# Squares of x summed as columns on TensorE, x normalised between the modulation tiles, and the first two blocks run together

### What does this kernel compute?

```python
def rmsnorm(x, g):
    y = x * lax.rsqrt(jnp.mean(x * x, axis=-1, keepdims=True) + EPS)
    return y * g

# one layer; mod = silu(c) @ w_ada + b_ada
sh1, sc1, g1, sh2, sc2, g2 = jnp.split(mod[:, None, :], 6, axis=-1)
h = rmsnorm(x, n1) * (1 + sc1) + sh1
u = h @ w_in                                  # 1024 x 7168
u_hy, u_fn, u_rx, u_ry, u_g = jnp.split(u, SPLITS, axis=-1)
kf = hyena_filters(L, fw1, fb1, fw2, fb2, fw3, ffreq)   # a small MLP with sin, then a DFT
y_a = hyena_branch(u_hy, hcw, hcb, kf, hbias) @ w_a
y_b = fnet_branch(u_fn) @ w_b
...                                           # RG-LRU scans give y_c
x = x + g1 * ((ga * y_a + gb * y_b + gc * y_c) @ w_o)
h = rmsnorm(x, n2) * (1 + sc2) + sh2          # SwiGLU FFN, residual, final norm
```

### Which lines change?

The load of x moves behind c_row and the first four modulation tiles, and that of vec behind x. The sum of squares no longer goes through VectorE: the squares of a tile are eight weight matrices for products with two columns of ones, so the sums come out with tokens on partitions. The root and the reciprocal are taken of 8 columns instead of 1024; eight products of ones with a diagonal matrix put 1/rms back on all partitions as a row in PSUM. x is multiplied by that row between modulation products 5 and 6. h is then a multiplication and an addition in one operation on VectorE, and ScalarE only copies it. Blocks 0 and 1 run in one loop over the tiles of h.

```diff
@@ -334,8 +334,9 @@
 def first_half():
 
     blocks = BLOCKS
-    s = [("rms", 0)]
-    between = {1: [("rstd", 0)], 2: [("rstd", 1)], 4: [("f0s", 0), ("f1", 0)]}
+    s = [("xsq", k) for k in range(3)] + [("f0s", 0)]
+    between = {0: [("xsq", 3), ("xsq", 4)], 1: [("xsq", 5), ("xsq", 6)], 2: [("xsq", 7)], 3: [("f1", 0), ("rms", 0)],
+               4: [("spread", 0)], 5: [("xhat", 0)]}
     for j in range(MOD_FIRST):
         s += [("ada", j)] + between.get(j, [])
     s += [("h", 0), ("f1s", 0), ("w3", 0)]
@@ -449,8 +450,6 @@
             small += [("f", 1, 0), ("f", 1, 1)]
         if kind == "taps":
             small += [("taps", i, j) for j in taps_part(rest[0])]
-        if kind == "rms":
-            small += [("rms", 0), ("rms", 1)]
         if kind in ("ss", "rmsh"):
             small.append((kind, i))
         if kind == "K":
@@ -534,14 +533,15 @@
         shift0 = sb(st, "shift0", [P, KD])
         f_w1, f_w2 = sb(st, "f_w1", [FILT_EMB, P]), sb(st, "f_w2", [FILT_HID, P])
         f_vec, f_bias = sb(st, "f_vec", [P, 3]), sb(st, "f_bias", [P, 2])
+        rms_col = sb(st, "rms_col", [P, NL])
         w_hi = [sb(st, f"w_hi{s}", [P, D], F32R) for s in range(2)]
         w_lo = [sb(st, f"w_lo{s}", [P, D], F32R) for s in range(2)]
         u_out = [sb(st, f"u_out{s}", [P, L]) for s in range(U_OUT)]
         st.close()
 
         xsq = [temps1[:, 4 * s:4 * s + 4, :].rearrange("p a b -> p (a b)") for s in range(2)]
-        xsq_sum = temps1[:, 8:12, :].rearrange("p a b -> p (a b)")
-        rstd = ab1[:, 8:12, :].rearrange("p a b -> p (a b)")
+        rms_diag = temps1[:, 8:12, :].rearrange("p a b -> p (a b)").rearrange("p (j c) -> p j c", j=NL)
+        rms_ident = ab1[:, 15, 0:P]
 
         feats = taps[0:FILT_EMB, 0, 0:4, :].rearrange("p a b -> p (a b)")
         arg = taps[:, 0, 4:8, :].rearrange("p a b -> p (a b)")
@@ -600,6 +600,7 @@
         banks = ctx.enter_context(nc.psum_tensor("ps", [P, 8 * BANK], F32))
         ps = [banks[:, BANK * b:BANK * (b + 1)] for b in range(8)]
         small_order, wide_order, a_order, b_order = ring_orders()
+        rms_row, rms_sums = banks[:, 0:2 * BANK], ps[2]
         SMALL = Ring(sem, "small", ps[4:8], small_order)
         WIDE = Ring(sem, "wide", [banks[:, 0:2 * BANK], banks[:, 2 * BANK:4 * BANK]], wide_order)
         A = Ring(sem, "a", ps[0:4], a_order)
@@ -627,7 +628,8 @@
         taps_made, tapsq_made, tapsum_made = sem("taps_made"), sem("tapsq_made"), sem("tapsum_made")
         kinv_made, bf_made = sem("kinv_made"), sem("bf_made")
         z_made, w3_summed, w3_high = sem("z_made"), sem("w3_summed"), sem("w3_high")
-        xsq_made, xsq_used, xsq_summed = sem("xsq_made"), sem("xsq_used"), sem("xsq_summed")
+        xsq_made, xsq_used, rms_made = sem("xsq_made"), sem("xsq_used"), sem("rms_made")
+        rms_ident_in, diag_made, row_made = sem("rms_ident_in"), sem("diag_made"), sem("row_made")
         ada_used, mod_made = sem("ada_used"), sem("mod_made")
         hx_made, hi_made, lo_made = sem("hx_made"), sem("hi_made"), sem("lo_made")
         h_own_made = sem("h_own_made")
@@ -702,9 +704,11 @@
             sp.dma_start(f_w1[:], dr["f_w1"]).then_inc(filt_in, 16)
             sp.dma_start(f_w2[:], dr["f_w2"]).then_inc(filt_in, 16)
             sp.dma_start(f_vec[:], dr["f_vec"]).then_inc(filt_in, 16)
+            sp.dma_start(c_row[:], dr["c_row"]).then_inc(c_in, 16)
+            stream_to(TILE["ada", 3] + 1)
             for k in range(KD):
                 sp.dma_start(x_in[:, k, :], dr["x"][k]).then_inc(x_loaded[k], 16)
-            sp.dma_start(c_row[:], dr["c_row"]).then_inc(c_in, 16)
+            sp.dma_start(rms_ident, dr["ident"]).then_inc(rms_ident_in, 16)
             sp.dma_start(vec[:], dr["vec"]).then_inc(vec_in, 16)
             stream_to(TILE["split", 0] + 1)
             stream_to(TILE["split", 1] + 1)
@@ -880,6 +884,12 @@
                 mm(out, w_pair[0], x_pair[1], start=False, stop=False)
                 return mm(out, w_pair[1], x_pair[0], start=False, stop=last)
 
+            def block_tiles(i, k):
+                s = SPLITS_OF["blk", i][0] % 2
+                cols = slice(k * P, (k + 1) * P)
+                out, x = WIDE.place(("blk", i)), [[h[:, k, BANK * t:BANK * (t + 1)] for h in (h_hi, h_lo)] for t in range(2)]
+                return [out[:, BANK * t:BANK * (t + 1)] for t in range(2)], (w_hi[s][:, cols], w_lo[s][:, cols]), x
+
             for kind, i, *rest in PH1:
                 if kind == "f1":
                     pe.wait_ge(sin_ready, 1)
@@ -901,13 +911,21 @@
                         mm(SMALL.place(u), h2_hi[:, j * P:(j + 1) * P], w, start=True, stop=False)
                         mm(SMALL.place(u), h2_lo[:, j * P:(j + 1) * P], w[0:FILT_HID], start=False,
                            stop=True).then_inc(SMALL.done_sem(u), 1)
-                if kind == "rms":
-                    pe.wait_ge(consts_set, 2)
-                    pe.wait_ge(xsq_summed, 1)
-                    for t in range(2):
-                        SMALL.open(pe, ("rms", t))
-                        mm(SMALL.place(("rms", t)), ones[:], xsq_sum[:, BANK * t:BANK * (t + 1)], start=True,
-                           stop=True).then_inc(SMALL.done_sem(("rms", t)), 1)
+                if kind == "xsq":
+                    if i == 0:
+                        pe.wait_ge(consts_set, 2)
+                    pe.wait_ge(xsq_made, i + 1)
+                    for j in range(NL):
+                        ins = mm(rms_sums[:, 2 * j:2 * j + 2], xsq[i % 2][:, j * P:(j + 1) * P],
+                                 ones[:, 0:2], start=i == 0 and j == 0, stop=i == KD - 1 and j == NL - 1,
+                                 skip_group_check=True)
+                    ins.then_inc(xsq_used, 1)
+                if kind == "spread":
+
+                    pe.wait_ge(diag_made, 1)
+                    for j in range(NL):
+                        ins = mm(rms_row[:, j * P:(j + 1) * P], ones[:], rms_diag[:, j, :], start=True, stop=True)
+                    ins.then_inc(row_made, 1)
                 if kind == "rmsh":
                     SMALL.open(pe, ("rmsh", 0))
                     pe.wait_ge(xsq_made, KD + 1)
@@ -944,19 +962,34 @@
                                 ins = mm(out, fwd[:, f, w, :], ab1[:, DFT_ROWS[f"{name}{f}"], :], start=m == 0,
                                          stop=m == len(terms) - 1)
                         ins.then_inc(SMALL.done_sem(u), 1)
-                if kind == "blk":
+                if (kind, i) == ("blk", 0):
+
+                    for n in range(2):
+                        WIDE.open(pe, ("blk", n))
+                    for k in range(KD):
+                        pe.wait_ge(hi_made, k + 1)
+                        for n in range(2):
+                            pe.wait_ge(whi_made, n + 1)
+                            out, w, x = block_tiles(n, k)
+                            for t in range(2):
+                                mm(out[t], w[0], x[t][0], start=k == 0, stop=False)
+                        pe.wait_ge(lo_made, k + 1)
+                        for n in range(2):
+                            pe.wait_ge(wlo_made, n + 1)
+                            out, w, x = block_tiles(n, k)
+                            for t in range(2):
+                                mm(out[t], w[0], x[t][1], start=False, stop=False)
+                                ins = mm(out[t], w[1], x[t][0], start=False, stop=k == KD - 1)
+                            if k == KD - 1:
+                                ins.then_inc(WIDE.done_sem(("blk", n)), 1)
+                if kind == "blk" and i >= 2:
                     u = ("blk", i)
-                    s = SPLITS_OF[u][0]
                     WIDE.open(pe, u)
-                    pe.wait_ge(wlo_made, s + 1)
-                    w = (w_hi[s % 2], w_lo[s % 2])
+                    pe.wait_ge(wlo_made, SPLITS_OF[u][0] + 1)
                     for k in range(KD):
-                        if i == 0:
-                            pe.wait_ge(lo_made, k + 1)
+                        out, w, x = block_tiles(i, k)
                         for t in range(2):
-                            x = [h[:, k, BANK * t:BANK * (t + 1)] for h in (h_hi, h_lo)]
-                            ins = split_product(WIDE.place(u)[:, BANK * t:BANK * (t + 1)],
-                                                [part[:, k * P:(k + 1) * P] for part in w], x, k == 0, k == KD - 1)
+                            ins = split_product(out[t], w, x[t], k == 0, k == KD - 1)
                     ins.then_inc(WIDE.done_sem(u), 1)
                 if kind == "fn":
 
@@ -1138,6 +1171,8 @@
 
             act.wait_ge(filt_in, 16 * 4)
             take_filter(0)
+            act.wait_ge(c_in, 16)
+            fn(c_row[:], c_row[:], ACT.Silu).then_inc(csilu_set, 1)
 
             def split_high(s):
 
@@ -1172,27 +1207,22 @@
                     fn(h2_hi[:], h2f, ACT.Copy).then_inc(sin_ready, 1)
                 if kind == "sp" and i < 2:
                     softplus_part(i)
```

(65 more changed lines are left out.)

### Where does the old version spend its time?

One profiled execution on the slowest core, in us unless ns is written; L12 is line 12 of the kernel. 1 busy time (PEld: TensorE's weight loads), 2 busy tenths in 40 slices (PEclk: granted clock), 3 DMA queues, 4 the chain that ended last, 5 costly groups with the idle time before them and its releaser, 6 DMA issues.

```text
span 1039.2 us, 11595 instructions; the slowest of 8 cores (1017.1 to 1039.2 us)
## 1 busy us (share of the span) xinstructions
PE 940.1 (90%) x4380; PEld 799.5 (77%) x4380; DVE 629.3 (61%) x1052; ACT 299.0 (29%) x378; POOL 188.9 (18%) x209
## 2 busy tenths in 40 slices
PE   2138899999999899978999999999999989999995
PEld 0026677798977788857698786977779989999995
DVE  4888897997978975457499797896434120000002
ACT  5135112322232221235447152543660010000001
POOL 0000010111011011013622728416540000000000
PEclk9569788888889888878888888888888888888887
DMA  8691243562445337498155322382225545556661
GB/s 263 199 310 53 72 147 102 158 207 103 177 136 173 128 107 207 138 264 266 51 162 178 126 80 80 128 280 70 78 79 166 197 140 189 184 184 195 189 196 53
DMA packets 50365, 161.43 MB, mean 155 GB/s; under 512 B 6051, under 2 KB 10740, under 8 KB 49414
## 3 DMA queue, kind: packets, MB, share of 16 engines
q1 hardware_dynamic: 44454, 140.77, 43.0%
q0 software_dynamic: 5856, 19.93, 5.1%
HBM read 140.04 MB, written 20.63 MB: 155 GB/s over the span
## 4 chain that ended last, share of the span: by engine, by line
PE 64%; DVE 21%; DMA 6%; issue 4%; ACT 2%; POOL 2%; SPq 1%; DVEq 0%; ACTq 0%; POOLq 0%
PE ps L984 25%; PE ps L1108 6%; PE ps L879 6%; PE ps L881 6%; PE ps L880 6%; PE ps L944 5%; DMA raw<-in_weights 3%; PE ps L1054 2%; PE ps L1021 2%; DVE temps L1537 1%; DVE raw L1464 1%; DVE t_b L1607 1%; DVE temps L1538 1%; PE ps L1044 1%; PE ps L902 1%
## 5 line engine op out<-in xcount | busy, mean ns | idle before, releaser
L879 PE MATMUL ps<-h_hi,w_hi 128*128 128x512 f32 x256 | 110.5, 431 | 23.9 <-DVE h_lo L1476 23.9
L984 PE MATMUL ps<-h,raw 128*128 128x171 f32 x704 | 126.5, 348 | 2.8 <-DVE h L1640 2.8
L984 PEld LDWEIGHTS ps<-h,raw 128*128 128x128 f32 x704 | 123.6, 221 | 3.2 <-issue 3.0
L1655 DVE TENSOR_TENSOR acts<-acts,ps 128x171 f32<-128x171 f32 x22 | 7.3, 332 | 166.4 <-PE ps L984 166.4
L881 PE MATMUL ps<-h_hi,w_lo 128*128 128x512 f32 x256 | 107.7, 421 | 0.0
L880 PE MATMUL ps<-h_lo,w_hi 128*128 128x512 f32 x256 | 107.5, 420 | 0.0
L984 PEld LDWEIGHTS ps<-h_own,raw 128*128 128x128 f32 x576 | 100.0, 219 | 5.0 <-DMA raw<-in_weights 3.5
L984 PE MATMUL ps<-h_own,raw 128*128 128x171 f32 (+1 forms) x576 | 100.8, 345 | 3.2 <-DMA raw<-in_weights 3.2
L879 PEld LDWEIGHTS ps<-h_hi,w_hi 128*128 128x128 f32 x256 | 52.8, 206 | 40.3 <-issue 23.4
L831 POOL DMA_DIRECT2D scratch_u_s<-u_out x16 | 9.0, 560 | 328.3 <-DVE u_out L1518 328.3
L1054 PE MATMUL ps<-xr,r_mats 128*128 128x512 f32 x128 | 67.6, 691 | 0.0
(11 more groups left out here) (218 smaller groups left out, 1665.0 us busy)
## 6 DMA issues: line engine op xcount, KB each, us to landing
raw<-in_weights SPq DMA_DIRECT2D x194, 512.0 KB, 4.5
k_in<-scratch_k_s SPq DMA_DIRECT2D x36, 256.0 KB, 4.9
scratch_u_s<-u_out POOLq DMA_DIRECT2D x16, 512.0 KB, 3.6
scratch_k_s<-kst POOLq DMA_DIRECT2D x32, 256.0 KB, 7.4
x_in<-in_x SPq DMA_DIRECT2D x8, 512.0 KB, 9.4
u_in<-scratch_u_s SPq DMA_DIRECT2D x8, 512.0 KB, 5.3
xr<-scratch_u_s SPq DMA_DIRECT2D x8, 512.0 KB, 4.6
decay<-in_decay SPq DMA_DIRECT2D x2, 1024.0 KB, 13.1
```

The lines of the kernel that those rows point to most:

```text
L879: mm(out, w_pair[0], x_pair[0], start=first, stop=False)
L984: ins = mm(ring.place(u)[:, 0:width], w_at(k), x_at(k), start=k == 0, stop=k == count - 1)
```

### What were the times without the change?

| what | number |
|---|---|
| median of 3 runs | 1042.66 us (1041.66 to 1044.59) |
| the profiled execution | 1040.98 us, span of its slowest core 1039.2 us |
| PE busy | 940.1 us, 90% of the span |
| PEld busy (weight loads, beside PE) | 799.5 us, 77% |
| DVE (VectorE) busy | 629.3 us, 61% |
| ACT (ScalarE) busy | 299.0 us, 29% |
| loads of weights | 194 of 512 KB, median 4.5 us from issue to landing |
| 46.0 to 60.3 us | DMA share 0.92, 279 GB/s; PE busy 0.05 us |
| 160 to 290 us | PE busy 129.92 of 130.00 us |

### Faster or slower?

The kernel now needs 2.4% more time.

The changed kernel takes 1064.37 us (median of 10 runs, 1060.43 to 1085.96), the kernel before 1042.64 us beside it: a ratio of 1.0238 with a 95% interval of 1.0163 to 1.0314 that lies wholly above 1. In some executions of every kernel the cores of a die are granted a lower clock; the ratios leave these out, and where too few others were left only medians are given. The profiled execution took 1064.14 us; its slowest core is core 2, with a span of 1062.3 us.

A forecast was written before the change was run, and what follows sets the result against it. Bound until 60 us by modulation products and their loads, then by VectorE to 99.11 us, then one long TensorE stretch. With h 11 to 24 us later, less 4 us for its loop, it predicted 1054 us, range 1041 to 1066.

The forecast's parts named there:

- which path counts: First stage to 99.11 us: VectorE, making h, then the filter's Sin and w3, frees the first block's buffer; shifts reach the end.
- the paired blocks: Blocks 0 and 1 in one loop: fill TensorE's holes, but VectorE ends later there anyway, so worth nothing by themselves.
- the shorter h loop: VectorE's h loop: two operations of 1.28 us become about 0.7 and 1.2 us, some 4 us saved over eight tiles.
- the price of the sums: 64 two-column products on TensorE: eight per tile of x cost 2.2 to 3.8 us, 18 to 31 us in all.
- The slow case of the forecast: Sums at the slow clock: 31 us, ending at 47 us, with h starting near 85 us instead of 61.19.
- the fast case: Sums at the fast clock: 18 us, ending at 37 us, with h starting near 72 us instead of 61.19.
- The fast price: TensorE's sums priced from four like products already in the kernel: eight weight loads in 1.12 us at clock 0.86.
- the start of the sums: Sums on TensorE begin from about 16 us on, since x comes behind c_row and four tiles.
- what stands behind the sums: After the sums: about 10 us to the root and spreading, some 10 us of 1/rms products, about 15 us of modulation products.
- The way to faster: Small products pipeline better, sums end near 29 us, h starts at about its old time: 1038 us; faster given 0.15.

### Why the prediction had the direction right and half the size

**The main cause.** Summing the squares of x as columns put 64 small products on TensorE, in 128 passes that took 27.4 us (19.1 to 46.5 us on the slowest core). VectorE takes its work in order, and in its list the reciprocal of the rms stood ahead of twelve of the sixteen modulation products, and the products of x with it ahead of ten. So VectorE waited for 20.1 us, the ring of four tiles filled, and from 40 to 51 us nothing was loaded. h began at 83.0 us instead of 60.6 us in the mean of the cores, its shorter loop gave back 3.9 us, and block 0's buffer was freed at 117.1 us instead of 98.5 us. Behind that TensorE is busy nearly all the time (906.2 of 944.3 us on the slowest core, 900.2 of 940.1 us before), so these 18.6 us reach the end: 1064.37 us against 1042.64 us, 21.7 us more. The 3 us beyond the shift are not explained. With the norm moved behind the modulation products the buffer was freed at 104.1 us; with the squares added on VectorE and eight products left, at 106.1 us; with both, at 101.0 us. The kernel with both took 1017.86 to 1027.28 us, among the fastest runs of the kernel before beside it (1023.75, 1026.34 and 1027.16 us). Long sums and the place of what waits for them in VectorE's order make the loss together: either one removed gives back 11 to 13 of the 18.6 us, both 16.1 us.

**Right: which path counts.** The prediction said that VectorE's chain (modulation, h, the filter's Sin and w3, then the first taps) sets the end of the first stage. On the slowest core VectorE is idle for about 5 us between the start of h and the taps (34.4 us), nearly all of it in waits for ScalarE, and 18.6 us of shift at the taps stand beside 21.7 us in the time.

**Right: the paired blocks are worth nothing by themselves.** In the changed kernel TensorE ended the pair near 114.2 us on the slowest core, and the taps began there at 118.0 us. With the two blocks in turn again, TensorE ended near 115.6 us and the taps began 0.5 us later in the mean of the cores; that kernel stood at 1.0230 of the kernel before beside it, with the pair it was 1.0238, each within 0.8%.

**Right: the shorter h loop.** Some 4 us were forecast; from the start of h to the taps 38.0 us became 34.1 us.

**Wrong: the price of the sums, and with it the largest part of the missing time.** The prediction gave 18 us for the sums at the faster clock and 31 us at the slower, laid h between 72 and 85 us, and put its likeliest time, 1054 us, between the two. There was no middle: the sums took 27.4 us, at the slow pace from the first pass to the last. 1054 us is 11.3 us above the kernel before; with the 4 us of the loop this stands for an h some 15.3 us later, near 76.5 us, and with the 35 us laid for the steps between, for sums that end near 41.5 us. They ended at 46.5 us, and h began at 83.6 us. From the span of the slowest core before to that of the changed kernel (1039.2 and 1062.3 us) it is 23.1 us, 11.8 us more than forecast: 5.0 us from the end of the sums, 2.1 us from the steps between them and h, 0.5 us from the h loop and the work behind it, and 4.2 us behind the taps, where the prediction had nothing and the runs show no cause.

The slow case of the forecast, an h 24 us later less 4 us, gives 1063 us, near the measured time, but in part by luck. Its 31 us come from five weight loads in 1.19 us, which count the last load in full. A load of the sums lasts 0.33 us and the next one starts after 0.214 us; (1.19 - 0.33) / 4 is 0.215 us, the pace that was measured. The sums also began 3 us later than laid, and the terms add up to 82 us for h, not 85 us (16 + 31 + 10 + 10 + 15); those of the fast case end the sums at 34 us, not 37 us. These errors and the 4.2 us behind the taps largely cancel.

The trace before spoke for the slow case. Its products of the filter's second layer ran at 42 us, in a stretch whose granted clock was 0.50, the lower of the two levels (1.2 of 2.4 GHz), and those of the first layer at 7 us took as long. What it did not show is whether a long run of small products would bring the higher level. Both lines of the timeline before, and that stretch:

```profile
6.79 3.77 PE L876 MATMUL ps<-taps,f_w 17*128 17x512 f32 x4 [6.79 <-DMA f_vec<-in_f_vec]
...
42.27 3.78 PE L889 MATMUL ps<-taps,f_w 64*128 64x512 f32 x4 [15.13 <-ACT taps L1166]
```

```profile
42.00:47.00 5.00, 3.78 (x4) 1.17 (x4) 4.60 (x9) 1.77 (x3) 0.00 (x0) 0.50 0.57 177
```

The fast price, 0.14 us per pass, came from a place in the middle of a long dense stretch at a clock of 0.86. A price must be taken at the clock of the place where the work will stand. The Trainium skill, "TensorE: Matmul & The Clock Gate", Part 1, says that the default state is throttled and that activity releases the throttle; that the engine is slow at first agrees with the 3.77 us of these first products. The release is not seen in the sums, and there the measurement decides: the second layer's products right behind 27.4 us of passes without a pause took 3.77 us again.

**Wrong by little: the start of the sums.** They were laid at about 16 us and began at 19.06 us on the slowest core, since the first tile of x landed at 17.86 us. With the four modulation tiles loaded behind x the sums began 3.3 us earlier and the taps 2.5 us earlier, so up to the taps the load order is a small part of the loss. The ratio of that kernel was 1.0152 (1.0092 to 1.0211), lower than the 2.5 us explain, though the interval overlaps that of the changed kernel; what more the load order is worth stays open.

**Nearly right: what stands behind the sums.** Forecast were 10 us to the products of x with 1/rms, 10 us for these and 15 us for the ten modulation products left; measured on the slowest core were 11.5 us (46.5 to 58.0), 9.1 us and 16.6 us to the start of h (67.0 to 83.6). The 15 us came from an even pace of 1.5 us, and that was not seen: four products found their tiles in the ring and took 4.7 us, the six behind them waited for loads and took 11.0 us, 1.8 us each.

VectorE stood at the reciprocal for 20.1 us while the next four tiles were loaded into the ring. The Trainium skill, "TensorE: Matmul & The Clock Gate", Part 1, "Architectural detail: the array is 16× 32×32, not 1× 128×128", calls the queues of ScalarE and VectorE strict FIFO, and this wait agrees.

**The way to faster did not happen.** It needed sums that end with the last tile of x near 29 us. They ended 17 us later; ScalarE, which squares the tiles, waited 2.36 us for TensorE before each of the last ones.

### What carries over to other kernels?

Work taken from a busy engine is priced on the engine that gets it, by rows of that engine in the same stretch and at the same clock: an addition of 1.35 us per tile on VectorE (seven in 9.46 us) became 3.4 us per tile on TensorE (eight in 27.44 us), which looked idle. The seven additions in the kernel before:

```profile
13.63 9.46 DVE L1450 TENSOR_TENSOR temps<-temps 128x1024 f32<-128x1024 f32 x7 [0.25 <-ACT temps L1181]
```

And where an engine works in order, a step that waits for a long chain goes behind the work that empties a ring of buffers, or the loads stop as well: here the place of that step alone was worth 13.0 of 18.6 us at the taps.

### What did the runs show of the hardware?

A TensorE pass of a product with 128x128 f32 weights took 0.214 us with two columns and 0.215 us with 64 (27.44 and 27.54 us for 128 passes), so here 64 columns cost no more than two.

27 us of these passes without a pause, with two columns or with 64, left TensorE at its slower pace: the four passes of the filter's second layer right behind them took 3.77 and 3.78 us, as much as at a granted clock of 0.50 in the kernel before. In the first block of the kernel before, a pass of 512 columns of h took 0.63 us at 67.1 us and 0.39 us from 72.2 us on; the granted clock was 0.50 from 66 to 72 us and 0.99 from 72 to 80 us.

The clock that is listed with the first stretches can't be read as granted: it says 1.00 from 32 to 51 us in the changed kernel, where the same four passes take as long as at 0.50. In the kernel before one core lists 0.50 from 42 to 47 us and another 1.00, and both take 3.78 us for these passes. The durations tell the pace.
